# Large SBUF buffers at multiples of 128 bytes, and wider tiles of x, in a two-model kernel

## The diff under test

The two unused masks leave the table (`tab` shrinks from 1455 to 1216 columns, and its load from 663.5 KB with them), `tab` and `par` are padded to whole multiples of 64 columns (256 bytes), and a tile of x becomes 288 columns wide with 16 unused columns ahead of the meta tokens. All buffers from `par` on then start at multiples of 128 bytes, and the 256 tokens of every tile do too; a read of all 272 columns starts 64 bytes past a multiple. `R` moves by 64 bytes. No instruction is added or taken away.

```diff
-TB_ID, TB_CAUSAL, TB_CMP, TB_ROW, TB_STRICT, TB_INCL, TB_LEVEL = 0, 128, 256, 286, 288, 416, 544
+TB_ID, TB_CAUSAL, TB_CMP, TB_ROW, TB_LEVEL = 0, 128, 256, 286, 288
 TB_ONE = TB_LEVEL + 128 * len(LEVELS)
-NTAB = TB_ONE + 15
+NTAB = -(-(TB_ONE + 15) // 64) * 64
...
-    t[:, TB_STRICT:TB_STRICT + P] = np.where(i[None] < i[:, None], 0.0, -NEG)
-    t[:, TB_INCL:TB_INCL + P] = np.where(i[None] >= i[:, None], 0.0, NEG)
...
+XW = TM + 16
...
-        par = sb("par", NPARAM)
+        par = sb("par", -(-NPARAM // 64) * 64)
         h = sb("h", TT * D)
         xn = sb("xn", TT * D, True)
-        xT = sb("xT", KD * TM, True)
-        xT2 = sb("xT2", KD * TM, True)
+        xT = sb("xT", KD * XW, True)
+        xT2 = sb("xT2", KD * XW, True)
...
-        def kt_cols(buf, kt, c0, n, width=TM, base=0):
+        def kt_cols(buf, kt, c0, n, width=XW, base=XW - TM):
             return buf[:, base + kt * width + c0:base + kt * width + c0 + n]
...
-            act.dma_start(par[:, :], params).then_inc(sem("par_in"), 16)
+            act.dma_start(par[:, 0:NPARAM], params).then_inc(sem("par_in"), 16)
```

## What the kernel has to compute

```python
def first_block(...):                       # retention layer, then an attention layer, each with an embedding gate
    for i in range(DEPTH):
        if i < N_A:
            h = retention_layer(h, ret_norm[i], ret_w_in[i], ret_gn[i], ret_w_out[i])
        else:
            if i == N_A:
                shared = nsa_shared_kv(h, kv_norm, kv_w, ...)
            h = nsa_layer(h, nsa_norm[j], nsa_w_in[j], nsa_w_out[j], *shared)
        h = per_layer_embedding(h, p[i], ple_norm[i], ple_w_gate[i], ple_w_emb[i])
    return rmsnorm(h, final_norm)

def second_block(...):                      # gated delta rule beside attention, then a gated feed-forward
    h = jnp.concatenate([meta, x], axis=1)  # 16 + 256 tokens
    for l in range(DEPTH_2):
        u = rmsnorm_2(h, attn_norm_w[l])
        proj = u @ w_in[l]
        ...
        h = h + jnp.concatenate([o_gdn, o_fox], axis=-1) @ w_out[l]
        h = h + swiglu(rmsnorm_2(h, ffn_norm_w[l]), w_gate[l], w_up[l], w_down[l])
    return rmsnorm_2(h, final_norm_w)[:, N_META:]
```

## Where the time went without the edit

| what | value |
|---|---|
| time, median of 3 (range) | 1022.68 us (1018.86 to 1023.31) |
| profiled execution, its time / span | 1022.64 / 1020.8 us |
| TensorE matmul busy | 994.0 us (97%), 6364 matmuls |
| TensorE weight load busy | 866.0 us (85%) |
| VectorE / ScalarE / GpSimd busy | 620.7 / 472.7 / 113.1 us |
| mean granted clock of TensorE | 0.985 |
| share of TensorE in the chain that ended last | 88%, of which line 677 has 85% |

### Its profile

One profiled execution on the slowest core, in us unless ns is written; L12 is line 12 of the kernel. 1 busy time (PEld: TensorE's weight loads), 2 busy tenths in 40 slices (PEclk: granted clock), 3 DMA queues, 4 the chain that ended last, 5 costly groups with the idle time before them and its releaser, 6 DMA issues.

```text
span 1020.8 us, 15770 instructions
## 1 busy us (share of the span) xinstructions
PE 994.0 (97%) x6364; PEld 866.0 (85%) x6364; DVE 620.7 (61%) x884; ACT 472.7 (46%) x818; POOL 113.1 (11%) x117
## 2 busy tenths in 40 slices
PE   8999999999999999999999999999999899999996
PEld 7988777879989999997778789877877799999885
DVE  4964456558865654756544669965642566666542
ACT  6334545457445533545533676634332454443432
POOL 1000122000400001012300023121200001111000
PEclk9999999999999999999999999989996999999999
DMA  8735444544556742330035435311110355555551
GB/s 293 289 125 206 138 151 165 182 172 146 206 203 216 280 165 83 125 129 38 1 127 203 165 129 178 131 60 42 42 42 1 117 193 173 199 178 194 170 202 42
DMA packets 23372, 150.55 MB, mean 147 GB/s; under 512 B 3548, under 2 KB 3832, under 8 KB 5896
## 3 DMA queue, kind: packets, MB, share of 16 engines
q1 hardware_dynamic: 22960, 149.39, 42.1%
q10 hardware_dynamic: 344, 0.18, 0.1%
HBM read 148.50 MB, written 1.05 MB: 147 GB/s over the span
## 4 chain that ended last, share of the span: by engine, by line
PE 88%; DVE 6%; ACT 1%; DMA 1%; issue 1%; SPq 1%; POOL 0%; ACTq 0%; POOLq 0%; DVEq 0%
PE psum L677 85%; DVE ring_parts L1874 2%; DMA ring<-in_weights 1%; DVE R L2158 1%; PE psum L756 1%; PE psum L1071 1%; ACT high_parts L1479 1%; PE psum L1368 0%; ACT R L1486 0%; DVE R L2221 0%; PE psum L1077 0%; PE psum L1239 0%; SPq L618 0%; POOL small L2415 0%; PE psum L1200 0%
## 5 line engine op out<-in xcount | busy, mean ns | idle before, releaser
L1874 DVE TENSOR_TENSOR ring_parts<-ring,high_parts 128x1024 fp32r<-128x1024 f32 (+1 forms) x272 | 332.8, 1264 | 166.5 <-ACT high_parts L1479 165.6
L1479 ACT CAST high_parts<-ring 128x1024 fp32r<-128x1024 f32 x268 | 267.3, 1048 | 213.7 <-PE psum L677 166.1
L677 PE MATMUL psum<-xT_parts,high_parts 128*128 128x256 f32 (+1 forms) x960 | 218.3, 286 | 1.5 <-DVE ring_parts L1874 1.0
L677 PE MATMUL psum<-xT_parts,ring_parts 128*128 128x256 f32 (+1 forms) x672 | 193.0, 287 | 0.0
L677 PE MATMUL psum<-high_parts,R_parts 128*128 128x512 f32 (+1 forms) x592 | 177.1, 374 | 4.0 <-DVE R_parts L2327 1.8
L677 PE MATMUL psum<-high_parts,xT_parts 128*128 128x512 f32 (+1 forms) x528 | 174.0, 406 | 2.0 <-DVE xT_parts L519 2.0
L677 PEld LDWEIGHTS psum<-xT_parts,high_parts 128*128 128x128 f32 x960 | 163.9, 190 | 3.0 <-DVE ring_parts L1874 1.7
L677 PE MATMUL psum<-R_parts,high_parts 128*128 128x256 f32 x832 | 160.6, 281 | 0.0
L677 PEld LDWEIGHTS psum<-R_parts,high_parts 128*128 128x128 f32 x832 | 131.6, 188 | 0.0
L677 PEld LDWEIGHTS psum<-xT_parts,ring_parts 128*128 128x128 f32 x672 | 127.5, 190 | 0.1
L677 PEld LDWEIGHTS psum<-high_parts,R_parts 128*128 128x128 f32 (+1 forms) x592 | 105.0, 179 | 24.6 <-issue 3.3
(11 more groups left out here) (297 smaller groups left out, 1093.0 us busy)
## 6 DMA issues: line engine op xcount, KB each, us to landing
ring<-in_weights SPq DMA_DIRECT2D x136, 1024.0 KB, 4.8
h<-in_x SPq DMA_DIRECT2D x4, 256.0 KB, 4.3
ring<-in_weights SPq DMA_DIRECT2D x4, 256.0 KB, 5.9
G<-in_gains SPq DMA_DIRECT2D x2, 512.0 KB, 7.6
out<-xn SPq DMA_DIRECT2D x2, 512.0 KB, 3.1
R<-in_ret_tabs SPq DMA_DIRECT2D x1, 768.0 KB, 11.7
tab<-in_tabs SPq DMA_DIRECT2D x1, 663.5 KB, 6.1
G<-in_p_t SPq DMA_DIRECT2D x1, 512.0 KB, 7.0
```

The costliest lines, as they stand in the source:

```text
L677: return pe.matmul(out, lhsT, rhs, start=first, stop=last, skip_group_check=True)
L1479: act.copy(as_r(hi), value).then_inc(sem("units_high"), 1)
L1874: return dve.tensor_tensor(as_r(value), value, value_of(hi), ALU.subtract)
```

## Forecast, written ahead of the run

The prediction took TensorE's matmuls and their own spacing to bound the kernel. Of at most some 6 us from bringing x to R's pace it counted 2 us, forecasting 1020.5 us, 8 times in 10 between 1011 and 1025.

## Measured

About level: a run takes 0.25% more time than it did.

The changed kernel takes 1026.28 us (median of 22 executions, 1024.55 to 1029.84), the kernel before 1024.07 us (22 executions, 1018.86 to 1027.85) beside it. The ratio is 1.0025, with a 95% interval of 1.0013 to 1.0037: a quarter of a per cent slower, small but clear of its uncertainty.

The account below looks back on a forecast made before the run.

Parts of the forecast that it names:

- TensorE bounds the kernel, and only the cost of a matmul by its address can move: Whole kernel: waits run through TensorE's matmuls for 88% of the span; no instruction goes, the smaller table load lies off the path.
- an offset of 64 bytes seems to cost nothing that shows: Matmuls reading x or R: wholly off buffers no slower than half off, 118 against 119 ns moving, 231 against 233 ns stationary.
- x brought to R's old pace: Matmuls reading x: under 2 ns on at most twice 960, about 2 ns on at most twice 528; 2 of some 6 us counted.
- The other side as named: Some 4,600 large matmuls, R and x alike, gain 3 ns each, ending near 1008 us; faster by over 0.5% given 0.31.

## Looking back

### Why the prediction was wrong

The forecast was 1020.5 us, 1011 to 1025, with a change of less than 0.5% most likely and a gain rather than a loss. The kernel came out at 1026.28 us, 0.25% slower: a change as small as that, but the other way.

**Main cause.** The change brought the feed-forward's token tiles, which lie in the buffer R, to the same place as the weight tiles that they meet, counted in 256 bytes (their start addresses leave the same remainder by 256); before, they lay 64 bytes off. Their pace went from 117.6 to 120.0 ns for each of 1036 matmuls (121.81 to 124.28 us). R moved by 64 bytes with none of the rest of the change made the kernel 1.0033 times as long as before (1.0017 to 1.0049). These tokens alone put back by 64 bytes, with all else of the change kept, took it to 1019.72 us, 0.9973 of the kernel before (0.9958 to 0.9988). That run gave back more than the change had cost: of 6.4 us in the last 984 of these matmuls, 2.2 undo the loss (119.40 to 117.22 us), and 4.3 come from a still quicker pace (112.96 us) that the kernel before does not take there, with tokens and weights at the same bytes. So it is shown that the same place is slower than 64 bytes off; why it is, and what picks between the two quicker paces, is not.

**TensorE bounds the kernel, and only the cost of a matmul by its address can move: right.** The counts and the order are the same, and the difference lies in the pieces of TensorE in the chain of waits, save for 1.5 us of clock (below).

**The step that failed: "an offset of 64 bytes seems to cost nothing that shows".** It was drawn from two comparisons: buffers wholly off are no slower than those half off (118 against 119 ns moving, 231 against 233 ns stationary), and neighbouring tiles of x, at different offsets, take the same 0.70 us for three. Both asked only whether being off costs something. That being off could be the quicker place, so that aligning would cost, was not asked, although the wholly unaligned stage was the faster one. The second comparison was also too coarse: its starts are printed to 10 ns, and the later loss is 7 ns for three matmuls. To the nanosecond, the starts in that same trace do differ from tile to tile: three matmuls take 352, 356, 358 and 354 ns in turn with x moving and 693, 702, 691 and 694 ns with x stationary, repeating every four tiles, as the place of a tile of 1088 bytes does in 256 bytes. And one offset has two signs: with 256 columns of tokens moving, the same place as the weights gave 120.0 ns against 117.6; with tokens stationary and 512 weight columns moving, the same place gave the quicker pace, 60.14 against 60.70 us for 264 matmuls. The second is a gain that the change did bring, 1.23 us over three stages, and the first is larger, 2.47 us.

**x brought to R's old pace, counted as a gain of 2 of at most 6 us: wrong.** The first stage that moves x took 28.79 us against 28.66, and the long piece that moves x and R lost 0.43 us. With R put back to 64 bytes off and the new tiles of x kept, the time could not be told from before (1.0015, interval 0.9994 to 1.0037). Nor did the change bring x to one place: a new tile is 1152 bytes, four and a half times 256, so every second tile lies 128 bytes off the weights, and in the first stage three matmuls take 361 and 352 ns in turn.

**The other side as named, 64 bytes costing in every operand so that the kernel ends at 1008 us: wrong in its premise.** With all buffers moved by 64 bytes, so that no large one stands at a multiple of 128, each of four large pieces took what it takes in the changed kernel, to 0.01 us (124.27 us for the feed-forward and 60.14 us for the down-projection among them). It is the place of one operand relative to the other that counts.

**The base.** The forecast was reckoned from 1022.68 us, a median of three; over 22 executions the kernel before has 1024.07. Of the 5.8 us between forecast and result, 1.4 are this base, 2.2 the gain that did not come and 2.2 the loss that did. The mean granted clock of single executions goes from 0.977 to 0.986 in the kernel before and from 0.977 to 0.985 in the changed one, so the profiles' whole difference in span, 3.9 us, is not the change's: 1.5 us of it is a stretch near 660 us at the lower clock level, which a second profile of the kernel before shows too, for longer.

### What to carry to other kernels

Before aligning buffers, ask which operand meets which: compare the spacing of matmul starts for each pair of operands, and move one buffer at a time, since the same 64 bytes gained for a stationary operand and lost for a moving one here. A difference of 2 ns in a pace that a thousand matmuls share is 2 us, and it is read from the chain's long pieces by dividing by their count, not from the mean length of an instruction. Where one buffer serves as moving operand in one stage and as stationary in another, give each stage its own offset inside the buffer: the kernel that did so was the only one here faster than before. That gain rests on the quicker pace that was not explained: at 117.8 ns it would have ended, by an estimate from its own times (1019.72 + 4.3), near 1024 us, no faster than before.

### What was not expected of the hardware

With 256 columns moving out of R at full clock, three steady paces appear: 113.3, 117.8 and 120.0 ns (112.96, 117.22 and 119.40 us for 984 matmuls, up to the start of the next stage, 1.4 to 1.5 us after the last of them starts). At the weights' place modulo 128 and 256 bytes the pace was 120.0 ns in the three layouts that have it. 64 bytes off, both of the quicker ones appear, in one and the same trace and at the same operand addresses (0.34 us for three matmuls ahead of a short wait and 0.35 us behind it; the other way round in the layout with only the feed-forward's tokens put back). A second profile of the unchanged kernel gave 117.23 us, so the pace repeats for one program; what sets it ahead of the stretch stays open. 128 bytes off, the moving tokens took 118.7 ns on average, and tokens as stationary operand were the slowest: 61.59 us for the down-projection. The length of a weight load goes along with the pace, in part: in the feed-forward a load takes 192 ns at 120.0 ns, 188 ns at 113.3, and at 117.8 the loads of low parts 192 and those of high parts 188; yet 128 bytes off all take 188 ns at 118.7.

The Trainium skill, page "SBUF — State Buffer", section "Specifications (TRN2)", gives SBUF lines of 16 bytes and a price for each access that crosses to a new one. By that rule every start here would cost the same, all being multiples of 64 bytes with contiguous columns; the paces of 113.3 to 120.0 ns show that starts matter beyond it, and do so in pairs of operands. Why the two operands' places matter together was not tested by any run here.
